# Identity turnings into a free PSUM bank, put ahead of and between the first matmuls of a hybrid encoder step

### What does this kernel compute?

```
def project_in(h, pos, norm1_g, w_in, b_forget, q_norm_g, k_norm_g):
    xn = rmsnorm(h, norm1_g)
    z = jnp.einsum('btd,de->bte', xn, w_in)
    rq, rk, rv, rg, fq, fk, fv, ff, ga, gb = jnp.split(z, cuts, axis=-1)
...
def merge_and_mlp(h, ret_o, fox_o, ga, gb, w_ret_out, w_fox_out, w_o, norm2_g, w_ff1, w_ff2):
    m = jax.nn.sigmoid(ga) * (ret_o @ w_ret_out) + jax.nn.sigmoid(gb) * (fox_o @ w_fox_out)
    h = h + m @ w_o
    u = jax.nn.relu(rmsnorm(h, norm2_g) @ w_ff1)
    return h + (u * u) @ w_ff2
```

### What was edited?

A helper `warm(count)` issues `count` transposes of the identity against itself, 128 by 128, into the first 128 columns of `ps`, which nothing reads. At this stage of the program that memory is one of the six banks of `ps_mlp`, first written for tile 2, later in TensorE's own list. It is called with 10 before the turning of tile 0, with 24 after it, and with 20 after the turning of tile 1 and of tile 2. These are 74 transposes in all, each with its weight load. No other engine's list and no semaphore count changes.

```
@@ -863,12 +863,21 @@
         pe.wait_ge(const_in, 32)
         nc.tensor.transpose(po[:, 0:KC], g1r[:], ident[0:KC, 0:KC]).then_inc(g1_ok, 1)
+
+        def warm(count):
+
+            for _ in range(count):
+                nc.tensor.transpose(ps[:, 0:P], ident[:], ident[:])
+
+        warm(10)
         turn_rows_pe(pe, 0)
         pe.wait_ge(g1_rd, 1)
+        warm(24)
         for i in range(2):
             pe.wait_ge(a_lo, 2 * i + 1)
             strip_step(pe, 0, i, range(0, 4))
             turn_rows_pe(pe, i + 1)
+            warm(20)
         for i in range(2):
             pe.wait_ge(a_lo, 2 * i + 2)
             strip_step(pe, 0, i, range(4, KC))
```

### Where does the old version spend its time?

The page is one execution under the profiler, slowest core; times in us unless marked ns, Lnnn a source line. Parts: engine busy times, 40 slices in busy tenths (PEclk is TensorE's granted clock), DMA queues, the critical chain, the costliest instruction groups (busy, mean ns, idle before and its releaser), DMA issues.

```text
span 2171.2 us, 31090 instructions
## 1 busy us (share of the span) xinstructions
PE 2128.0 (98%) x12606; PEld 1990.0 (92%) x12606; DVE 1077.9 (50%) x2207; ACT 541.6 (25%) x1103; POOL 57.4 (3%) x102
## 2 busy tenths in 40 slices
PE   7799999999999999999999999999999999999998
PEld 5688888889998899989989999999999999999998
DVE  4445632266666666665565635663333333333343
ACT  4533200022222222221142314341211212122130
POOL 1000000000000000000000000000000000000000
PEclk9899999999999999999999999999999999999999
DMA  5322232433232333236435453001111111111112
GB/s 190 104 80 78 84 120 80 139 121 105 90 115 67 124 124 105 90 124 221 141 118 159 155 166 91 26 26 58 49 39 49 49 46 42 49 49 40 49 39 81
DMA packets 187218, 199.78 MB, mean 92 GB/s; under 512 B 9600, under 2 KB 156744, under 8 KB 187088
## 3 DMA queue, kind: packets, MB, share of 16 engines
q1 hardware_dynamic: 173728, 148.85, 22.4%
q0 software_dynamic: 13360, 49.05, 5.9%
HBM read 144.50 MB, written 53.37 MB: 91 GB/s over the span
## 4 chain that ended last, share of the span: by engine, by line
PE 93%; DVE 4%; ACT 1%; DMA 1%; issue 1%; SPq 0%; ACTq 0%; DVEq 0%
PE ps_mlp L317 38%; PE ps_dense L317 24%; PE ps_mlp L339 18%; PE ps_out L987 4%; PE ps_scores L956 3%; PE ps_turn L940 2%; PE ps_scores L1032 1%; PE ps_turn L933 1%; PE ps_scores L1038 1%; PE ps_scores L1037 1%; DVE w_lo L304 1%; ACT act_hi L374 0%; PE ps_turn L938 0%; DMA w_raw<-in_w_in 0%; DVE act_lo L380 0%
## 5 line engine op out<-in xcount | busy, mean ns | idle before, releaser
L317 PE MATMUL ps_dense<-act_hi,w_lo 128*128 128x352 f32 (+2 forms) x1152 | 384.6, 334 | 0.6 <-DVE gated L1712 0.6
L317 PE MATMUL ps_dense<-act_hi,w_hi 128*128 128x352 f32 (+2 forms) x1152 | 384.2, 333 | 0.0
L317 PE MATMUL ps_dense<-act_lo,w_hi 128*128 128x352 f32 (+2 forms) x1152 | 383.7, 333 | 0.0
L317 PE MATMUL ps_mlp<-act_hi,w_lo 128*128 128x352 f32 x864 | 280.8, 325 | 0.0
L317 PE MATMUL ps_mlp<-act_lo,w_hi 128*128 128x352 f32 x864 | 279.0, 323 | 0.0
L317 PE MATMUL ps_mlp<-act_hi,w_hi 128*128 128x352 f32 x864 | 278.5, 322 | 0.0
L293 ACT CAST w_hi<-w_raw 128x1024 fp32r<-128x1024 f32 x128 | 133.6, 1045 | 472.1 <-PE ps_mlp L317 283.3
L317 PE MATMUL ps_mlp<-u_hi,w_lo 128*128 128x352 f32 x768 | 248.1, 323 | 0.0
L317 PE MATMUL ps_mlp<-u_lo,w_hi 128*128 128x352 f32 x768 | 246.4, 321 | 0.0
L317 PE MATMUL ps_mlp<-u_hi,w_hi 128*128 128x352 f32 x768 | 246.1, 320 | 0.0
L317 PEld LDWEIGHTS ps_dense<-act_hi,w_hi 128*128 128x128 f32 x1152 | 217.3, 189 | 4.9 <-issue 1.6
(11 more groups left out here) (281 smaller groups left out, 3112.3 us busy)
## 6 DMA issues: line engine op xcount, KB each, us to landing
w_raw<-in_w_in SPq DMA_DIRECT2D x65, 512.0 KB, 4.6
w_raw<-in_w_ff SPq DMA_DIRECT2D x64, 512.0 KB, 3.9
gates<-stage POOLq DMA_DIRECT2D x24, 528.0 KB, 3.5
stage<-gates SPq DMA_DIRECT2D x16, 528.0 KB, 3.7
negc_rows<-neg_cumsum SPq DMA_DIRECT2D x8, 792.0 KB, 7.5
rotated<-stage POOLq DMA_DIRECT2D x8, 536.0 KB, 3.0
fox_out_T<-fox_stage POOLq DMA_DIRECT2D x8, 528.0 KB, 4.8
ret_gate_T<-gates SPq DMA_DIRECT2D x8, 528.0 KB, 4.4
```

Of the source, the lines that this page charges most:

```text
L317: mm = nc.tensor.matmul(bank(n)[:, 0:w], lhs[:, k, m0:m0 + P], rhs[:, k, c:c + w], start=(x == 0), stop=(x == 3 * kc - 1))
```

### What were the times without the change?

| | |
|---|---|
| time, median of 3 runs | 2173.83 us (2172.04 to 2173.98) |
| the profiled execution: its own time | 2172.89 us |
| its span, first to last instruction | 2171.2 us |
| TensorE matmul busy | 2128.0 us, 98% of the span |
| weight load, VectorE, ScalarE, GpSimd busy | 92%, 50%, 25%, 3% |
| mean granted TensorE clock | 0.994 |

### Did it help?

New time over old: 0.9976, so close to no change.

| | before | after |
|---|---|---|
| median of 10 runs each | 2173.24 us (2169.73 to 2173.98) | 2167.56 us (2165.07 to 2168.53) |
| ratio | | 0.9976, 95% interval 0.9966 to 0.9985 |
| span of the profiled execution | 2171.2 us | 2164.2 us |
| mean granted clock | 0.994 | 0.995 |

The change makes the kernel faster by 5.7 us by the medians; the interval of the ratio corresponds to 3.3 to 7.4 us. The forecast of 2168.3 is 0.7 off, inside its range. The parts of that gain did not come out as forecast, and most of what follows is about them.

What follows compares the result with a forecast made beforehand. TensorE, 98% busy, was taken as the bound, with half-clock early bursts. Gains of 2.16, 1.67 and 1.70 us sum to 5.53, giving 2167.4 from 2172.89; a typical gain of 4.6 set the forecast at 2168.3, range 2166.3 to 2172.0.

Steps and rivals of the forecast that it cites:

- Burst one to three at full clock: TensorE's first three matmul bursts, mostly at half clock before, run at full clock: 2.16, 1.67 and 1.70 us won.
- The turnings cost nothing: The four added groups fit TensorE's early waits: 0.07 us lost ahead of tile 0, counted as 0; 0.7 bound for the 24.
- Turnings leave the clock low: Rival: the added turnings run at half clock and three places cost 6.1 us, giving 2179.0; chance 0.05.
- The sign from the end of the program: Near 2158.61 to 2168 us turnings alone held the full clock over 8 us; taken as evidence that turnings keep it.
- All of the wait ahead of the spread moves with tile 8: Wait of 12.16 us before 89.84: its loads stand behind the last tile's low part, so the early gain reaches the end.
- a spread later than 85: Sign that the prediction is wrong: the spread of scales, at 89.84 us before, starting later than 85.
- the shorter half-clock stretch behind the spread: Stretch following 89.84 us, not touched by the change; a shift of its clock rise was taken as 0, bound 0.7 us.
- The correction from 5.5 to 4.6: Burst one may have 4 to 5 fewer slow matmuls in other runs before, 0.9 us, so the typical gain is 4.6.

Runs made afterwards that it cites:

- e1: The changed kernel without the two groups of 20 turnings, keeping the 10 and the 24 ahead of burst one; 2167.81 us.
- e2: The changed kernel without the 10 and the 24 turnings, keeping the two groups of 20; 2167.26 us.
- e3: The changed kernel with 48, 40 and 40 turnings in place of 24, 20 and 20; 2169.55 us.
- e8: The changed kernel with plain float32 identity matmuls in place of the turnings, half as many calls (5, 12, 10, 10); 2167.30 us.
- e11: The kernel before with only 34 filler turnings behind the last matmul of strip 0, none at the change's four places; 2170.57 us, ratio 0.9992.
- e12: The changed kernel with 54 turnings more behind the last matmul of strip 0, 256 instructions added in all; 2169.43 us.
- e6: The kernel before with only 110 turnings in the wait ahead of the spread of the scales; 2168.22 us.
- e10: The changed kernel with 10, 28, 21 and 28 turnings, plus 110 in the wait ahead of the spread; 2162.48 us, ratio 0.9951.
- e9: The changed kernel with 10, 28, 21 and 28 turnings instead of 10, 24, 20 and 20; 2166.14 us.
- e4: The changed kernel with 110 turnings more in the wait ahead of the spread of the scales; 2165.13 us.

### Why was the prediction right, and where it was not?

*Burst one to three at full clock: 5.53 us.* Right. Measured 5.06: tile 1 is turned at 14.12 (forecast 13.94), tile 2 at 20.40, tile 3 at 30.16. The half microsecond is in small things: the start of a burst after a pause costs 0.1 more than I reckoned (0.33 us from the first matmul to the second, 0.23 after that), in burst one twice, and burst one began at 10.89 instead of 10.87. e1 and e2 show the two halves singly.

*The turnings cost nothing.* Right at all four places: the pauses left are 0.45, 0.16 and 0.88 us (forecast 0, 0.3 and 0.8), and the 10 ahead of tile 0 delay it by no more than 0.07. e3 shows the price once they stick out: 0.11 us each.

*Turnings leave the clock low* (the rival on the other side). Wrong: in the changed kernel the clock rises among the 24 (3.24 us, where half clock throughout would be 5.3), with nothing but turnings before it, and e8 finds plain matmuls no better. The sign from the end of the program had pointed the right way.

*All of the wait ahead of the spread moves with tile 8.* This is the step that failed. It moved, but grew by 1.9 us, since the last store of turned rows landed 1.4 us late (4.0 instead of 2.6), with a fetch of instructions in it, and the loads behind it took 0.5 longer. I had looked only at the low part as SyncE's condition and left out the stores, which stand beside it in the same list. By my own sign, a spread later than 85, this step was wrong: it starts at 86.67. So the sum, 5.1 by the profile, should have gone on with 5.1 - 1.9 = 3.2.

*What was missing.* The sum had no term for instruction count. e11 prices it at 1.7 us at the tail, e12 takes it back. With 0.6 for the shorter half-clock stretch behind the spread (I had taken 0 with a bound of 0.7), the sum of what the runs show is 3.2 + 1.7 + 0.6 = 5.5 us, against 5.7 by the medians. The profiled pair differs by 1.5 more, the clock's fall in the retention heads, for which the sum had no term either. Why the medians do not show this 1.5 is open.

*The correction from 5.5 to 4.6.* Its reason, that an execution of before can lose less in burst one than the profiled one, is seen in e6 (tile 3 at 33.1). How often it happens was not measured, so the size of the 0.9 is not shown. That the forecast came within 0.7 us is luck in part, owed to errors of opposite sign: the front lost 1.9 on its way and the tail gave 1.7.

### What carries over to other kernels?

Identity turnings into a free bank, in pauses of 2.3 to 3.5 us ahead of a burst, cost nothing here as long as they ended before the wait did (0.45, 0.16 and 0.88 us of it were left), and the bursts behind them ran at full clock, 0.23 us a matmul; in e3, where they stuck out, each cost 0.11 us. Each such place must be sized from its own gap. The one gap of 12 us here was worth about 2.3 us (e6 without the 1.7 of the tail) to 3.7 us (e10 against e9, by their distances to before). The number of instructions moved the instruction fetches here, once in 256, and the stores with a fetch in them that something waited for landed 1.4 to 2.3 us late (after, e4, e8 and e12 at the spread, before and e12 at the tail): when two kernels differ by some 2 us, compare the tail, the landing times and the places where the clock falls before giving the difference to the edit, or rebuild with a filler of other length. Follow every semaphore in the waiting engine's list to its landing, not only the one that ended the wait in one profile.

### What did the runs show of the hardware?

Full clock and half clock stand here for a granted clock of 1.00 and 0.50: matmuls of 128x512 start 0.23 us apart at the one (10.89 to 14.12 in the changed kernel, where the duration listed is 0.39 or 0.40) and 0.43 at the other (19.50 to 22.60 in the kernel before, which the stretch view gives as 0.50). Up to the first fall that view gives 1.00, although the distances at the start show half clock (burst one of the kernel before, 0.43 us apart). In the changed kernel 7.40 to 8.40 us has seven turnings running and 9.40 to 10.40 ten, and both say 1.00 (busy time and count by engine, then clock, DMA share, GB/s):

```profile
7.40:8.40 1.00, 1.00 (x7) 1.00 (x7) 0.92 (x2) 0.96 (x2) 0.07 (x1) 1.00 1.05 385
9.40:10.40 1.00, 1.00 (x10) 0.80 (x8) 1.00 (x2) 1.00 (x3) 0.00 (x0) 1.00 1.01 397
```

With a packet of 16 KB of the instruction queue in it, the 128 KB store of turned rows landed 1.4 to 2.0 us later (4.0 to 4.6 us in four profiles, 2.6 in the ten others) and the store of the output which the last copy waits for 1.8 to 2.3 later (4.4 in before and 4.9 in e12, 2.6 elsewhere). The 512 KB stores of turned rows took 4.8 to 5.4 us instead of 3.5 with such a packet in them, in four kernels. In the changed kernel TensorE's matmuls go on 0.23 us apart while such a packet passes at 65.7 us.

Float32 transposes of 128 by 128, the identity against itself, raised the clock (24 of them took 3.24 us in the changed kernel, with nothing but turnings since 3.11) and held it: 110 of them took 12.17 us in e10, and the ten matmuls behind them 1.35 us instead of 2.47.
